# Attention scores of long rows: two maps alternated, values between the turned blocks, both exponentials first

### What does this kernel compute?

```python
def block(args):                       # one block of 128 queries, all heads, both maps m
    q_blk, i = args
    s = jnp.einsum('bhmqd,bhmkd->bhmqk', q_blk, kt)      # d = 64
    q_pos = i * QBLOCK + jnp.arange(QBLOCK)
    s = jnp.where(key_pos[None, :] <= q_pos[:, None], s, NEG_INF)
    p = jax.nn.softmax(s, axis=-1)
    a = p[:, :, 0] - lam * p[:, :, 1]
    return jnp.einsum('bhqk,bhkv->bhqv', a, vt)
```

### What does the change do?

On PE, the scores of a long unit are now made by the function that was used for short ones: for each stretch of four key blocks, the two maps' products alternate, both maps' PSUM slots are waited for at the start, and both masks come at the end. In a unit's turn PE now does: both maps' scores two units ahead, first group turned, values of the unit before, second group turned. Before it was: first map's scores, first group, second map's scores, second group, values. On ACT, both exponentials of the next long unit come before the copies of the turned groups. On DVE, the output of the unit two back comes before the maximum of the first map two ahead.

```diff
@@ ACT
             for u in range(H * T):
                 if u + 1 < H * T:
                     exponentials(u + 1, 0)
+                if u + 1 < BIG:
+                    exponentials(u + 1, 1)
                 turned_out(u, 0)
-                if u + 1 < H * T:
+                if BIG <= u + 1 < H * T:
                     exponentials(u + 1, 1)
                 if UNITS[u][0] >= 4:
                     turned_out(u, 1)
@@ DVE
                 if u + 2 < H * T and one_bank(u + 2):
                     maxima(u + 2)
-                elif u + 2 < H * T:
-                    maximum(u + 2, 0)
                 if u >= 2:
                     head_out(u - 2)
+                if u + 2 < BIG:
+                    maximum(u + 2, 0)
@@ PE
-            def scores(u, m):
+            def both_scores(u):
 
                 n = UNITS[u][0] + 1
-                slot_free(u, m)
+                slot_free(u, 0)
+                if not one_bank(u):
+                    slot_free(u, 1)
                 for c0 in range(0, n, 4):
                     c1 = min(n, c0 + 4)
...
+                    for i in range(3):
+                        for m in range(2):
+                            dst = score_tile(u, m, P * n)[:, P * c0:P * c1].rearrange("p (k n) -> p k n", n=P)
+                            w, moving = parts(u, m, c0)[i]
+                            pe.matmul(dst, w, moving, start=(i == 0), stop=(c1 < n and i == 2))
                 mask(u, 0)
                 mask(u, 1)
@@ PE
-            for u in range(2):
-                for m in range(2):
-                    scores(u, m)
+            both_scores(0)
+            both_scores(1)
             for u in range(H * T):
-                for group in range(2):
-                    if u + 2 < H * T and not one_bank(u + 2):
-                        scores(u + 2, group)
-                    elif u + 2 < H * T and group == 0:
-                        both_scores(u + 2)
-                    if group == 0 and part_turned(u):
-                        turn_part(*part_turned(u))
-                    if group == 0 and u >= FIRST_OUT:
-                        early_out(*out_step(u))
-                    if group <= UNITS[u][0] // 4:
-                        turn_weights(u, group)
+                wide = UNITS[u][0] >= 4
+                if u + 2 < H * T:
+                    both_scores(u + 2)
+                if part_turned(u):
+                    turn_part(*part_turned(u))
+                if u >= FIRST_OUT:
+                    early_out(*out_step(u))
+                turn_weights(u, 0)
                 if u:
                     values(u - 1)
+                if wide:
+                    turn_weights(u, 1)
```

More of the change, by code:

```diff
@@ L1519, in slot_free @@
                     pe.wait_ge(exp_done, last_in_slot(u, m))
-            def scores(u, m):
-                n = UNITS[u][0] + 1
-                slot_free(u, m)
[L1525 to L1530, removed]
             def both_scores(u):
@@ L1535, in both_scores @@
                 slot_free(u, 0)
-                for i in range(3):
-                    for m in range(2):
-                        w, moving = parts(u, m, 0)[i]
-                        pe.matmul(score_tile(u, m, P * n).rearrange("p (k n) -> p k n", n=P), w, moving,
-                                  start=(i == 0), stop=False)
+                if not one_bank(u):
+                    slot_free(u, 1)
+                for c0 in range(0, n, 4):
+                    c1 = min(n, c0 + 4)
+                    for i in range(3):
[3 more added lines that the diff above has]
+                            pe.matmul(dst, w, moving, start=(i == 0), stop=(c1 < n and i == 2))
                 mask(u, 0)
```

### What did one profiled run look like?

The page is one execution under the profiler, slowest core; times in us unless marked ns, Lnnn a source line. Parts: engine busy times, 40 slices in busy tenths (PEclk is TensorE's granted clock), DMA queues, the critical chain, the costliest instruction groups (busy, mean ns, idle before and its releaser), DMA issues.

```text
span 1219.5 us, 15203 instructions
## 1 busy us (share of the span) xinstructions
PE 1095.0 (90%) x5344; PEld 897.0 (74%) x5345; DVE 825.3 (68%) x798; ACT 667.2 (55%) x804; POOL 365.5 (30%) x450
## 2 busy tenths in 40 slices
PE   5999999979996999972899999999999999999940
PEld 3888888846884768862688888888888888888830
DVE  5413136664666543459489889888998998988826
ACT  5222122043675443223377878777787878887720
POOL 4028129940175434102022222122122212122210
PEclk7999999995998999985899999999999999999975
DMA  8211110030000010142799999999999999999729
GB/s 281 80 52 51 45 52 9 1 138 17 19 20 34 19 35 22 66 180 101 263 353 378 387 391 380 394 408 380 405 401 380 385 380 387 372 368 365 282 95 396
DMA packets 67612, 267.38 MB, mean 219 GB/s; under 512 B 16112, under 2 KB 16752, under 8 KB 50672
## 3 DMA queue, kind: packets, MB, share of 16 engines
q1 hardware_dynamic: 56624, 245.82, 52.6%
q0 software_dynamic: 9792, 16.80, 3.7%
q10 hardware_dynamic: 1152, 4.19, 0.8%
HBM read 259.96 MB, written 25.69 MB: 234 GB/s over the span
## 4 chain that ended last, share of the span: by engine, by line
PE 80%; DVE 7%; POOL 6%; ACT 3%; DMA 2%; issue 2%; POOLq 0%; SPq 0%; ACTq 0%; DVEq 0%
PE ps L1564 12%; PE ps L1566 12%; PE ps L1565 12%; PE ps L1730 10%; PE ps L1438 7%; PE ps L1735 5%; PE ps L1529 4%; PE ps L1448 4%; PE ps L1450 4%; PE ps L1449 4%; PE ps L1559 2%; POOL rp L577 2%; POOL inv L539 2%; PE ps L1661 1%; DVE ew_lo L1357 1%
## 5 line engine op out<-in xcount | busy, mean ns | idle before, releaser
L722 ACT ACTIVATE ew_hi<-ew_raw 128x2048 fp32r<-128x2048 f32 x198 | 374.6, 1914 | 82.7 <-DMA ew_raw<-in_expert_w_up 47.7
L1357 DVE TENSOR_TENSOR ew_lo<-ew_raw,ew_hi 128x2048 fp32r<-128x2048 f32 x132 | 296.5, 2289 | 33.7 <-ACT ew_hi L722 33.0
L1564 PE MATMUL ps<-ew_hi,xT_hi 128*128 128x512 f32 x528 | 210.6, 399 | 8.4 <-DVE ew_lo L1357 4.8
L1566 PE MATMUL ps<-ew_hi,xT_lo 128*128 128x512 f32 x528 | 207.2, 392 | 0.0
L1565 PE MATMUL ps<-ew_lo,xT_hi 128*128 128x512 f32 x528 | 206.9, 392 | 0.0
L1364 DVE TENSOR_TENSOR ew_lo<-ew_raw,ew_hi 128x2048 fp32r<-128x2048 f32 x66 | 149.7, 2290 | 19.8 <-ACT ew_hi L722 19.4
L661 POOL COPY idx<-slots 128x1 int32 (+1 forms) x33 | 42.5, 1287 | 294.3 <-ACT y L722 294.3
L1448 PE MATMUL ps<-w_hi,hn_lo 128*128 128x512 f32 x320 | 126.4, 395 | 1.2 <-DVE w_lo L1041 1.2
L1450 PE MATMUL ps<-w_hi,hn_hi 128*128 128x512 f32 x320 | 125.5, 392 | 0.0
L1449 PE MATMUL ps<-w_lo,hn_hi 128*128 128x512 f32 x320 | 125.5, 392 | 0.0
L1564 PEld LDWEIGHTS ps<-ew_hi,xT_hi 128*128 128x128 f32 x528 | 100.1, 190 | 28.8 <-issue 5.0
(11 more groups left out here) (256 smaller groups left out, 1869.1 us busy)
## 6 DMA issues: line engine op xcount, KB each, us to landing
ew_raw<-in_expert_w_gate SPq DMA_DIRECT2D x66, 1024.0 KB, 7.8
ew_raw<-in_expert_w_up SPq DMA_DIRECT2D x66, 1024.0 KB, 8.8
ew_raw<-in_expert_w_down SPq DMA_DIRECT2D x66, 1024.0 KB, 7.4
w_raw<-in_w_in SPq DMA_DIRECT2D x40, 256.0 KB, 2.7
yin<-expert_rows SPq DMA_DIRECT2D x8, 1024.0 KB, 12.4
xin<-in_x SPq DMA_DIRECT2D x8, 512.0 KB, 8.2
wo_raw<-in_w_out SPq DMA_DIRECT2D x1, 4096.0 KB, 13.0
h<-in_x SPq DMA_DIRECT2D x8, 512.0 KB, 3.3
```

Of the source, the lines that this page charges most:

```text
L722: return nc.scalar.activation(dst, src, ACT.Copy)
L1357: dve.tensor_tensor(ew_lo[:, c, :], ew_raw[:, c, :], ew_hi[:, c, :].bitcast(F32), ALU.subtract)\
L1564: pe.matmul(dst, hi, w_hi, start=first, stop=False)
L1566: return pe.matmul(dst, lo, w_hi, start=False, stop=last)
```

### How long did it take before?

| what | value |
|---|---|
| time, median of 3 | 1219.97 us (1219.88 to 1221.63) |
| the profiled execution's own time | 1221.19 us |
| its span in the trace | 1219.5 us |
| PE busy | 1095.0 us (90%) |
| DVE busy | 825.3 us (68%) |
| ACT busy | 667.2 us (55%) |
| stretch 310 to 340 us: PE, DVE, ACT busy of 30.00 | 30.00, 20.52, 19.00, granted clock 1.00 |
| stretch 370 to 400 us: PE, DVE, ACT busy of 30.00 | 20.72, 17.76, 16.02, granted clock 0.89 |

### What happened to the run time?

Change in run time: +0.70%.

The changed kernel takes 1229.35 us (median of 4 runs, 1227.63 to 1230.32); the kernel before took 1220.04 us beside it (1219.88 to 1221.63). The ratio is 1.0070 with a 95% interval of 1.0047 to 1.0093: slower by 0.7%, some 9 us. Its profiled execution has a span of 1228.5 us, against 1219.5.

What follows compares the result with a forecast made beforehand. The prediction took PE to bound the kernel in the long rows. Its terms, -16 +24 -1 -4, summed to +3 us, giving 1223 us, with 1210 to 1238 us in 8 cases of 10.

Steps and rivals of the forecast that it cites:

- the ring: Long rows: copy, squares or weight split if any, and exponential run in series before PE's next scores; about +24 us.
- That PE bounds the long rows: Long rows: the chain of waits stays on PE, never idle, 5.03 us for one unit; savings and new waits both count.
- The alternated products: Long rows: a unit's twelve products fall from 2.48 us to about 1.35; about -16 us over twelve units at full clock.
- The new waits: Long rows: scores of unit u+3 wait for unit u+2's first exponential; eleven waits, five with squares, about +24 us.
- The start: Start, PE near half clock: alternation saves more, but units 0 to 2 wait for each other; about -1 us.
- The end of the long rows: Where the long rows end: second exponential comes earlier, idle time up to the combination shrinks; about -4 us.
- Later stages: After the long rows: stages follow unchanged.
- gaps that hold the clock low: Risk outside the sum, no chance of its own given: such gaps would cost 10 us or more.

### Why it became slower, and where the prediction was right and wrong

The main cause: with the change, PE and ACT work one after the other once per long unit. (A unit is one block of 128 queries for one head; the long rows are units 0 to 15.) PE turns a unit's second group last; ACT copies that group, makes squares or splits weights where they fall due, and only then makes the exponential that frees the PSUM slots for PE's next scores. PE waited for that exponential 13 times between 285 and 400 us, 29.1 us in total, where it had no such wait before. With the exponential alone put ahead of that copy the kernel took 1198.4 us instead of 1229.35, and of that wait 0.6 us was left. So the ring, with the lower clock that comes with its gaps, costs 31 us, and the change without the ring is 21 us faster than the kernel before.

All six kernels by the same places. The clock is the mean granted one, the wait is PE's longest one for an exponential between unit 4's and unit 16's scores, and the times are in us:

| kernel | unit 0's to unit 4's scores, clock | unit 4's to unit 16's, clock | longest wait | to the first residual addition | rest |
|---|---|---|---|---|---|
| before | 29.7, 0.54 | 61.4, 1.00 | none | 41.7 | 812.0 |
| changed | 23.9, 0.79 | 78.4, 0.89 | 2.71 | 38.5 | 813.3 |
| changed, exponential ahead of the copy | 21.5, 0.68 | 50.7, 1.00 | 0.30 | 37.9 | 813.4 |
| changed, values last | 26.2, 0.61 | 65.6, 1.00 | 1.26 | 37.3 | 811.7 |
| changed, ACT's order of before | 26.0, 0.67 | 83.2, 0.84 | 2.71 | 38.1 | 812.6 |
| changed, the maps' products in sequence | 29.8, 0.66 | 92.6, 0.82 | 2.71 | 38.3 | 813.8 |

The rest of the kernel takes the same time within 2.1 us in all six, and unit 0's scores start between 272.4 and 274.7 us. So what the change and the experiments do lies in these stages.

The steps of the prediction:

- That PE bounds the long rows, and that every new wait counts: right. PE's busy time fell by 24 us, and the kernel became 9 us slower.
- The alternated products, forecast at 1.35 us for a unit of 512 and 256 columns instead of 2.48: at full clock the trace has 1.31. The forecast of -16 us over twelve units is more than its own prices give, which is some -14 us with each row's length counted. With the masks counted too, the full-clock rows of both traces come to 15.6 us, so that as a price at full clock -16 was near, partly by luck. As a forecast of what the twelve units would save it failed: in the middle of the long rows, 61.35 us became 78.39, and 25.4 of that are waits, so that the rest shrank by only 8.4 us. Five of the units' scores ran at the lower clock, for instance 2.29 us instead of 1.31; with their masks and turned groups that is about 7 us, summed over their rows.
- The new waits, forecast as a copy, squares or a split, and an exponential in series, +24 us in eleven waits: measured 25.4 us in eleven. The unit with squares was put at 2.45 us from the start of the copy to the end of the exponential; PE waited 2.71.
- The start, forecast at -1 us: measured -5.8. The waits came (2.50 and 2.54 us ahead of the scores of units 1 and 2), but the low clock ended earlier: unit 4's scores started 6.1 us sooner and at full clock, and the granted clock from 280 to 310 us was 0.83 instead of 0.59. It was not the waits alone that did this. With the same waits but the two maps' products in sequence, unit 4's scores again started 29.8 us after unit 0's (29.7 before), and the clock was 0.66 from 300 to 310 us, where the changed kernel had 1.00. What else sets it was not found: with the products alternated the clock of this stage lay anywhere from 0.61 to 0.79.
- The end of the long rows, forecast at -4 us because the second exponential comes earlier: measured -3.2 up to the first residual addition. The size was near, but the reason given is not borne out: with the second exponential back in its old place on ACT this stage still took 38.1 us, against 38.5 in the changed kernel and 41.7 before. Part of the difference is one row: DVE's combination of the two maps held the chain for 2.95 us before and for 1.41 in the changed kernel.
- Later stages, forecast at no change: +1.3 us.

The sum was +3 us, and +9 was measured. The step that failed is the one on the alternated products: its price was read from rows at full clock and carried over to units of which five ran at half. The prediction had the low clock only as a risk in its last terms ("gaps that hold the clock low would instead cost 10 us or more") and not in the sum; it came and left 8.4 us of the 16. A start better than forecast by 5 us took part of that back. That was luck: it came from the clock, which the sum had left as it was before. The ring (+1.4), the end (+0.8), the later stages (+1.3) and the time up to unit 0's scores (-0.4) make up the rest.

That the gaps go with the lower clock is borne out by all six kernels. In the twelve units of the middle, the three with waits of up to 2.71 us before the scores had a granted clock of 0.89, 0.84 and 0.82. The other three, with no wait, 0.30 us and 1.26 us at most, had 1.00, two of them with alternated products. Whether the longest wait or their sum matters, these runs do not tell apart. By the Trainium skill, "TensorE: Matmul & The Clock Gate", section "HAM oscillation — how this bites in real kernels", waits between bursts of matmuls can put the clock down again for each burst. The changed kernel's trace agrees only in part: five of twelve units ran at the lower clock, and after the same wait of 2.71 us twelve products took 2.29 us once and 1.31 us in the next unit. So the gaps are not the whole of it. With ACT's order of before alone the waits were nearly the same, 29.4 us, and the clock from 310 to 380 us was 0.80 instead of 0.88, for 1234.89 us. What picks the units that run slow was not found.

### What carries over to other kernels?

Before a copy or an exponential is moved in one engine's order, follow the ring through all engines: what frees the buffer that the first engine wants next, and does it now stand behind something that this engine does last? Here moving one instruction on ACT turned a loss of 9 us into a gain of 21. And where a change puts new gaps between PE's work, give the lower clock a term in the sum; here rows from a stretch without gaps promised 16 us, and 8.4 came.

### What did the runs show of the hardware?

PE ran products of different partition halves (0 to 63 and 64 to 127) side by side even where the program has them in sequence: 2.24 us with their masks for twelve products that took 3.14 with other work between the maps. By the Trainium skill, "TensorE: Matmul & The Clock Gate", section "Part 3: Packing small matmuls — row/col tiling", matmuls in different row groups overlap; the 2.24 us against 3.14 agree, and so do the 1.70 us when the two maps alternate.

DVE's combination of the two maps took twice as long while POOL (GpSimd) was at work. The timeline of the kernel with the exponential ahead:

```profile
320.75 2.14 DVE L1169 SCALAR_TENSOR_TENSOR prob<-prob,mixc 128x768 f32<-128x768 f32 x1
320.77 1.29 POOL L610 TENSOR_TENSOR su<-su,gsgu 128x512 f32<-128x512 f32 x1
```

and the same combination in the changed kernel, with no POOL instruction beside it:

```profile
335.97 1.02 DVE L1167 SCALAR_TENSOR_TENSOR prob<-prob,mixc 128x768 f32<-128x768 f32 x1
```

That is 2.14 us against 1.02 for the same shape. By the Trainium skill, "SBUF — State Buffer", section "Who interferes with whom", a DVE instruction with two SBUF inputs contends with a GpSimd instruction that reads SBUF; these rows agree. In the fastest kernel measured here the row of 2.14 us lies on the chain of waits, which runs through DVE from 318 us on. The kernel before has such a row too, the combination of 2.95 us at 370.34 us. It has 640 columns, for which the one before it took 0.89 us, and it began 0.09 us after a POOL instruction of 2.35 us.
